# Key differences ahead of the odd head's maximum in a paired attention loop (8 cores, hybrid encoder block)

## Chip, cores and metric

One Trainium2 chip, one program on 8 of its cores. The time is the device time of the slowest core, in microseconds (us). All arithmetic is float32.

## What is computed

One layer of a hybrid encoder on 1024 tokens of width 1024: a bidirectional state-space branch and a latent attention branch, merged by gates, then an MLP. The change touches the attention branch (and, by one semaphore, the state-space branch). Its core:

```python
q = (rms_norm(q_lat, q_a_norm) @ w_q_b).reshape(b, s, 16, 96)
kv = (rms_norm(kv_lat, kv_a_norm) @ w_kv_b).reshape(b, s, 16, 64 + 64)
k_nope, v = jnp.split(kv, [64], axis=-1)
k_full = jnp.concatenate([k_nope, broadcast(k_pe)], axis=-1)     # k_pe: 32 rotary columns, shared by the heads
scores = jnp.einsum('bqhd,bkhd->bhqk', q_full, k_full) * 96 ** -0.5
probs = jax.nn.softmax(scores, axis=-1)
attn = jnp.einsum('bhqk,bkhd->bqhd', probs, v)
y_mla = attn @ w_mla_out
```

## The kernel before

Each core computes 128 query tokens against all 1024 keys, for 16 heads. Every matrix product is made of three matmuls of rounded operands (`three`, lines 204 to 209): an operand is split into a high part, copied and rounded by ScalarE, and a low part, the difference between the value and the high part, taken by VectorE. A weight tile is 128x1024: `w.split_hi` (ScalarE, L193) makes w_hi, `w.split_lo` (VectorE, L197) makes w_lo, and SyncE streams the raw tiles in.

The attention stage goes through eight pairs of heads; pair j has the heads 2j (even) and 2j+1 (odd). The keys of a pair come from the latent by `keys(j, half)` on TensorE, for 512 keys (a half) at a time, both heads together: the even head's 64 rows in the rows 0 to 63 of the PSUM bank ps_k, the odd head's in 64 to 127. From there ScalarE copies each head's rows to kT_hi (`split_k` of ScalarE, L1290) and VectorE takes the difference to kT_lo (`split_k` of VectorE, L1402, through `minus`, L1397). In the calls `split_k(j, half, s)` s is 0 for the even and 1 for the odd head. There is one kT tile pair for even heads and one for odd heads, so the next pair's keys may be written only after this pair's scores of that head are done (the wait on `s_mm`). TensorE's next `keys` waits until both heads' differences of the half before are taken (the wait on `k_lo`), since ps_k is one bank.

Each engine runs its own list in a fixed order; semaphores tie the lists together. For pair j:

- TensorE: scores of the even head, transposes of the last odd head's probabilities (`turn_p`), q of the next pair turned, `keys(j+1, 0)`, scores of the odd head, most of the products with the values of pair j-1 (`probs_v`), `keys(j+1, 1)`, the rest of those products, `turn_p` of the even head.
- ScalarE: copies of the turned probabilities, q, the even head's exponential, the two copies of the first key half of pair j+1, the odd head's exponential, in pairs 1, 2 and 4 (`EARLY`) a weight tile's w_hi, then the copy of the second key half of the even head, the attention outputs, the copies of the turned probabilities, and the second half's copy of the odd head.
- VectorE: `maximum(2j)` (the row maximum, L1410, and its scaling, L1412, which releases the exponential), differences of the turned probabilities and of q, `inverse(2j)` (L1416, the reciprocal of the sum, which waits for the exponential), the even head's key difference of the first half of pair j+1, `maximum(2j+1)`, the odd head's difference, `inverse(2j+1)`, in pairs 1, 2 and 4 the tile's w_lo, and the differences that answer to ScalarE's last four items. In pair 0 both key differences stand ahead of the maximum.
- GpSimd multiplies the probabilities by the reciprocal (L1278).

ScalarE's second copy of a half waits (`k_lo`) until VectorE has taken the first head's difference of that half.

In the state-space stage VectorE masks the edge columns of a small tile in one slot of its schedule (L914 to L916, semaphore `c_joined`) and convolves the tile in the next (L917 to L922).

Of the kernel before, what the change touches and what calls it, by code (L numbers as in the profile page):

```python
# [395 lines left out]
def stage_ssd(nc, ap, keep, sem):  # L396
# [5 lines left out]
    with ExitStack() as ctx:  # L402
# [50 lines left out]
        rows_in, group_in, gate_in = keep["small_in"], [sem(f"group_rows_in{s}") for s in range(2)], sem("gate_bias_in")  # L453
        pad_in, pad_done, conv_done, feat_done = sem("pad_in"), sem("pad_done"), sem("conv_done"), sem("feat_done")
        turned_mm, tok_done, left_done = sem("unit_turned"), sem("tok_done"), sem("left_done")
        c_part, c_joined, c_conv, cT_done, bT_done, z_done = sem("c_cross_copied"), sem("c_parts_joined"), sem("c_conv"), sem("cT_done"), sem("bT_done"), sem("z_done")
        gate_sum, gate_done = sem("gate_sum"), keep["gate_done"]
        dt_in, dt_exp, dt_done, suffix_done = sem("dt_in"), sem("dt_exp"), sem("dt_done"), sem("suffix_done")
        w_mm, w_exp, w_done = sem("state_weights_mm"), sem("state_weights_exp"), sem("state_weights_done")
# [6 lines left out]
        dve_step, conv_step, act_step, lat_done = sem("ssd_dve_steps"), sem("conv_steps"), sem("ssd_act_steps"), keep["lat_done"]  # L466
# [11 lines left out]
        def at(s, offset):  # L478

            g, i = divmod(s - offset, 3)  # L480
            return g if i == 0 and 0 <= g < GROUPS else None
# [241 lines left out]
        def _(dve):  # L723
# [8 lines left out]
            conv_steps = 0  # L732

            def conv(to, source, channels, done):

                nonlocal conv_steps
                ch = channels * (TAPS + 1)
                nc.vector.tensor_scalar(to, source(0), vec[:, ch:ch + 1], vec[:, ch + TAPS:ch + TAPS + 1],  # L738
                                        ALU.mult, ALU.add).then_inc(conv_step, 1)
                conv_steps += 1  # L740
                for k in range(1, TAPS):
                    dve.wait_ge(conv_step, conv_steps)
                    last = nc.vector.scalar_tensor_tensor(out=to, in0=source(k), scalar=vec[:, ch + k:ch + k + 1], in1=to,  # L743
                                                          op0=ALU.mult, op1=ALU.add)
                    if k < TAPS - 1:
                        last.then_inc(conv_step, 1)
                        conv_steps += 1
                last.then_inc(done, 1)
# [114 lines left out]
                    nc.vector.tensor_tensor(y_sum[:], y_sum[:], z_silu[g % 3][:], ALU.mult).then_inc(y_done, 1)  # L863

            def slot(s):
                u = s - 1
                q = (s - UNITS) // 2 - 1
                if s >= UNITS + 2 and s % 2 == 0 and q < GATE_QUARTERS:
# [4 lines left out]
                g = at(s, 7)  # L873
                if g is not None and not in_psum(g):
                    add_states(g, 1, 3)
                g = at(s, 8)
# [12 lines left out]
                if s == 5:  # L889
                    dve.wait_ge(w_exp, 2)  # L890
                    for d in range(2):
                        last = nc.vector.tensor_tensor(w_tab[:, d], w_tab[:, d], dt_tab[:, :, d * HEADS:(d + 1) * HEADS], ALU.mult)
                    chained(last)
                    for d, mask in enumerate((V_MASK_F, V_MASK_B)):
                        last = nc.vector.tensor_tensor(w_tab[:, d], w_tab[:, d],
                                                       vec[:, mask:mask + TT].unsqueeze(2).to_broadcast([P, TT, HEADS]), ALU.mult)
# [12 lines left out]
                g = at(s, 1)  # L909
                if g is not None:  # L910
                    dve.wait_ge(c_part, g + 1)
                    nc.vector.tensor_tensor(c_in[:], own[:, 0:CW], c_in[:], ALU.add).then_inc(left_done, 1)
                    dve.wait_ge(left_done, 2 * g + 1)
                    for cols, mask in ((slice(0, EDGE), V_LEFT), (slice(P + EDGE, CW), V_RIGHT)):  # L914
                        last = nc.vector.tensor_scalar(c_in[:, cols], c_in[:, cols], vec[:, mask:mask + 1], None, ALU.mult)
                    last.then_inc(c_joined, 1)  # L916
                g = at(s, 2)  # L917
                if g is not None:
                    dve.wait_ge(c_joined, g + 1)
                    if g:  # L920
                        dve.wait_ge(cT_done, g)
                    conv(c_sum[:], lambda k: c_in[:, k:k + P], 24 + g, c_conv)  # L922
                g = at(s, 4)
# [12 lines left out]
                g = at(s, 6)  # L936
# [8 lines left out]
                g = at(s, 7)  # L945
                if g is not None and not in_psum(g):
                    add_states(g, 3, 5)
                g = at(s, 8)
# [19 lines left out]
            for s in range(SLOTS):  # L968
                slot(s)
# [176 lines left out]
def stage_attention(nc, ap, keep, sem):  # L1146


    with ExitStack() as ctx:
# [36 lines left out]
        k_mm, k_hi, k_lo = sem("k_mm"), sem("k_hi_done"), sem("k_lo_done")  # L1186
# [19 lines left out]
        def k_count(j, half, s):  # L1206

            return 4 * j + (2 * half + s if j else 2 * s + half) + 1

        def k_bank(j, half):  # L1210
            return ps_s[1][:, 0:HALF] if (j, half) == (0, 1) else ps_k[:]
# [25 lines left out]
        def wait_k(engine, j, half):  # L1237

            if j % 4 == 3 and half == 1:
                engine.wait_ge(w.used, T_K + j // 4 + 1)  # L1240
            else:
                engine.wait_ge(k_mm, 2 * j + half + 1 - j // 4)
# [39 lines left out]
        def _(act):  # L1282
            def split_k(j, half, s):
                wait_k(act, j, half)
                if s == 1:
                    act.wait_ge(k_lo, k_count(j, half, 0))
                if j:
                    act.wait_ge(s_mm, 2 * j - 1 + s)
                hs = slice(half * HALF, (half + 1) * HALF)
                nc.scalar.activation(kT[s][0][0:NOPE, hs], k_bank(j, half)[s * NOPE:(s + 1) * NOPE, :], ACT.Copy).then_inc(k_hi, 1)  # L1290
# [66 lines left out]
            for s in range(2):  # L1357
                for half in range(2):
                    split_k(0, half, s)
            for j in range(PAIRS):  # L1360
                more = j + 1 < PAIRS
# [25 lines left out]
        def _(dve):  # L1387
# [8 lines left out]
            def minus(to, whole, hi):  # L1396
                return nc.vector.tensor_tensor(to, whole, hi.bitcast(F32), ALU.subtract)  # L1397

            def split_k(j, half, s):
                hs = slice(half * HALF, (half + 1) * HALF)  # L1400
                dve.wait_ge(k_hi, k_count(j, half, s))
                minus(kT[s][1][0:NOPE, hs], k_bank(j, half)[s * NOPE:(s + 1) * NOPE, :], kT[s][0][0:NOPE, hs]).then_inc(k_lo, 1)  # L1402

            def split_q(j):
                dve.wait_ge(qt_hi, j + 1)
                minus(qT[j % 2][1][0:QK, :], q_from(), qT[j % 2][0][0:QK, :]).then_inc(qt_lo, 1)

            def maximum(h):
                dve.wait_ge(s_mm, h + 1)
                nc.vector.reduce_max(top[:, h:h + 1], ps_s[h % 2][:], AX.X).then_inc(top_done, 1)  # L1410
                dve.wait_ge(top_done, h + 1)
                nc.vector.tensor_scalar(shift[:, h:h + 1], top[:, h:h + 1], -SM_SCALE, None, ALU.mult).then_inc(shift_done, 1)  # L1412

            def inverse(h):
                dve.wait_ge(exp_done, h + 1)
                nc.vector.reciprocal(rden[:, h:h + 1], den[:, h:h + 1]).then_inc(rden_done, 1)  # L1416

            def split_p(h):
                for b in range(2):
                    dve.wait_ge(pt_hi, 2 * h + b + 1)  # L1420
                    minus(pT_at(h, b, 1), pt_bank(b), pT_at(h, b, 0)).then_inc(pt_lo, 1)

            def split_out(j):
                dve.wait_ge(att_hi, 2 * j + 2)
                for s in range(2):
                    rows = slice(s * VD, (s + 1) * VD)
                    minus(attT[1][rows, j, :], ps_o[rows, s * P:(s + 1) * P], attT[0][rows, j, :]).then_inc(att_lo, 1)
# [17 lines left out]
            for i in range(2 * TT):  # L1445
# [7 lines left out]
                if i == 12:  # L1453
# [3 lines left out]
                    for n, (a, b) in enumerate(((q1, cosine), (q2, sine), (q1, sine), (q2, cosine))):  # L1457
                        last = nc.vector.tensor_tensor(rot[:, n], a, b[:, 0, :].unsqueeze(1).to_broadcast([P, A_HEADS, RH]), ALU.mult)
# [14 lines left out]
            for s in range(2):  # L1473
                for half in range(2):
                    split_k(0, half, s)
            for j in range(PAIRS):
                more = j + 1 < PAIRS
                maximum(2 * j)
                if j:
                    split_p(2 * j - 1)  # L1480
                if more:
                    split_q(j + 1)
                inverse(2 * j)
                if more:
                    split_k(j + 1, 0, 0)
                if j == 0:
                    split_k(j + 1, 0, 1)
                maximum(2 * j + 1)
                if more and j:
                    split_k(j + 1, 0, 1)  # L1490
                inverse(2 * j + 1)
                if j in EARLY:
                    w.split_lo(dve, T_MLA + EARLY[j])
                if more:
                    split_k(j + 1, 1, 0)
                if j:
                    split_out(j - 1)
                split_p(2 * j)
                if more:
                    split_k(j + 1, 1, 1)  # L1500
# [596 lines left out]
```

## Time and profile before

| | |
|---|---|
| median of 3 runs | 779.74 us (778.43, 779.74, 788.27) |
| the profiled execution's own time | 777.82 us |
| its span, slowest core (4) | 776.3 us; all cores 772.7 to 776.3 |
| TensorE matmuls busy | 730.2 us, 94% |
| VectorE busy | 624.1 us, 80% |
| ScalarE busy | 419.8 us, 54% |
| GpSimd busy | 200.6 us, 26% |

The span runs from the first to the last instruction of the slowest core; the time of the execution is 1.5 us longer. Times in rows count from the start of the span. The attention pairs lie between about 540 and 640 us. In a timeline row: start, duration, engine, line, operation, output<-inputs, shapes, number of instructions, and in brackets the engine's idle time ahead of it with what ended it. Matmul durations overlap and their ends are modelled.

### The profile page before, as it was taken

How to read it: one execution, taken by the hardware profiler on the slowest of the kernel's cores; microseconds unless marked ns; L12 is line 12 of the kernel's file. 1: busy time of each engine (PE TensorE's matmuls, PEld its weight loads, DVE VectorE, ACT ScalarE, POOL GpSimd, SP SyncE). 2: the span in 40 equal slices, each digit the busy share in tenths (PEclk: the TensorE clock that was granted, in tenths of full speed). 3: DMA queues.
4: the chain of work that ended last, by engine and by line, in shares of the span. 5: the costliest groups of instructions: out<-in, count | busy, mean ns of one | idle time of the engine just before them, and what ended most of it. 6: DMA issues, size and time to landing. Idle time of an engine off the chain costs nothing. (4 is left out here: it accounts for less than half of the span.)

```text
span 776.3 us, 9951 instructions; the slowest of 8 cores (772.7 to 776.3 us)
## 1 busy us (share of the span) xinstructions
PE 730.2 (94%) x3664; PEld 599.3 (77%) x3664; DVE 624.1 (80%) x805; ACT 419.8 (54%) x600; POOL 200.6 (26%) x272
## 2 busy tenths in 40 slices
PE   2999999999999999999999999998899998699996
PEld 2998878888887887878888666886677786478885
DVE  3747988879799787997878977787787878789986
ACT  5554275544525245252452565865576665487874
POOL 1000303308143181431814584300112112000000
PEclk9999999999999999999999999999999999799998
DMA  8825211221212312253122176749032329679990
GB/s 239 235 91 165 81 57 54 72 92 54 90 40 87 98 54 87 44 146 92 55 90 40 57 205 194 230 139 307 16 114 103 136 82 270 218 217 344 330 327 28
DMA packets 29583, 104.38 MB, mean 134 GB/s; under 512 B 3936, under 2 KB 4320, under 8 KB 29408
## 3 DMA queue, kind: packets, MB, share of 16 engines
q1 hardware_dynamic: 28512, 100.61, 40.4%
q0 software_dynamic: 1024, 3.15, 2.8%
q8 instruction: 29, 0.48, 0.3%
q14 instruction: 18, 0.15, 0.1%
HBM read 102.17 MB, written 1.57 MB: 134 GB/s over the span
## 5 line engine op out<-in xcount | busy, mean ns | idle before, releaser
L197 DVE TENSOR_TENSOR w_lo<-w_raw,w_hi 128x1024 fp32r<-128x1024 f32 x116 | 148.5, 1312 | 57.0 <-ACT w_hi L193 56.2
L207 PE MATMUL proj<-hT,w_hi 128*128 128x512 f32 x384 | 156.8, 408 | 0.0
L208 PE MATMUL proj<-hT,w_hi 128*128 128x512 f32 x384 | 151.6, 395 | 0.0
L209 PE MATMUL proj<-hT,w_lo 128*128 128x512 f32 x384 | 151.1, 393 | 0.0
L193 ACT ACTIVATE w_hi<-w_raw 128x1024 fp32r<-128x1024 f32 x116 | 118.6, 1054 | 59.1 <-PE proj L209 42.7
L743 DVE SCALAR_TENSOR_TENSOR conv_sum<-conv_in,vec,conv_sum 128x1024 f32<-128x1024 f32 x96 | 128.9, 1343 | 3.4
L207 PEld LDWEIGHTS proj<-hT,w_hi 128*128 128x128 f32 x384 | 72.2, 188 | 17.6 <-issue 1.7
L208 PEld LDWEIGHTS proj<-hT,w_hi 128*128 128x128 f32 x384 | 72.3, 188 | 17.2 <-issue 1.7
L209 PEld LDWEIGHTS proj<-hT,w_lo 128*128 128x128 f32 x384 | 72.2, 188 | 16.7
L531 POOL TENSOR_TENSOR conv_in<-conv_in,vec 128x14 f32<-128x14 f32 x48 | 12.2, 253 | 265.8 <-ACT conv_in L638 265.8
L692 ACT ACTIVATE conv_sum<-conv_sum 128x1024 f32<-128x1024 f32 x24 | 25.5, 1062 | 73.1 <-DVE conv_sum L743 72.9
L638 ACT ACTIVATE conv_in<-proj 128x512 f32<-128x512 f32 x48 | 25.9, 593 | 51.5 <-PE proj L209 46.5
L551 POOL TENSOR_TENSOR x_weighted<-x_tok,state_weights_selected 128x256 f32<-128x256 f32 x42 | 48.3, 1183 | 3.1 <-DVE state_weights_selected L899 3.1
L1278 POOL TENSOR_SCALAR probs<-probs,soft_rden 128x1024 f32<-128x1024 f32 x16 | 18.0, 1127 | 115.8 <-DVE soft_rden L1416 115.8
L197 DVE TENSOR_TENSOR w_lo<-w_raw_ahead,w_hi 128x1024 fp32r<-128x1024 f32 x33 | 41.8, 1308 | 2.7 <-ACT w_hi L193 2.5
L838 DVE SCALAR_TENSOR_TENSOR states<-ps_state,vec,states 128x256 f32<-128x256 f32 x72 | 31.4, 478 | 9.5 <-PE ps_state L1074 8.8
L193 ACT ACTIVATE w_hi<-w_raw_ahead 128x1024 fp32r<-128x1024 f32 x33 | 33.1, 1052 | 6.1 <-PE tail_acc L209 5.7
L548 POOL TENSOR_TENSOR x_weighted<-x_tok,state_weights 128x256 f32<-128x256 f32 x28 | 27.6, 1020 | 8.0 <-PE ps_state L1071 8.0
L738 DVE TENSOR_SCALAR conv_sum<-conv_in,vec 128x1024 f32<-128x1024 f32 x24 | 22.0, 918 | 8.1 <-POOL conv_in L533 8.1
L1397 DVE TENSOR_TENSOR kT_lo<-ps_k,kT_hi 64x512 fp32r<-64x512 f32 x30 | 20.6, 688 | 8.0 <-ACT kT_hi L1290 7.4
L993 PEld LDWEIGHTS turned<-ident,conv_sum 128*128 128x128 f32 x192 | 22.4, 140 | 3.3
L993 PE MATMUL turned<-ident,conv_sum 128*128 128x128 f32 x192 | 24.8, 272 | 0.0
(376 smaller groups left out, 1731.5 us busy)
## 6 DMA issues: line engine op xcount, KB each, us to landing
w_raw<-in_stream SPq DMA_DIRECT2D x124, 512.0 KB, 5.3
w_raw_ahead<-in_stream SPq DMA_DIRECT2D x49, 512.0 KB, 8.8
n_x<-in_x SPq DMA_DIRECT2D x8, 512.0 KB, 9.4
group_rows<-in_rows POOLq DMA_DIRECT2D x8, 256.0 KB, 4.9
scratch_y<-y_off POOLq DMA_DIRECT2D x8, 128.0 KB, 2.7
probs<-scratch_y SPq DMA_DIRECT2D x1, 1024.0 KB, 8.8
tail_post_row<-in_rows SPq DMA_DIRECT2D x2, 512.0 KB, 13.8
n_row<-in_rows SPq DMA_DIRECT2D x1, 512.0 KB, 7.9
```

The lines of the kernel that those rows point to most:

```text
L193: self.nc.scalar.activation(self.hi_of(n)[:], self.raw_of(n)[:], ACT.Copy).then_inc(self.hi_done, 1)
L197: self.nc.vector.tensor_tensor(self.lo_of(n)[:], self.raw_of(n)[:], self.hi_of(n)[:].bitcast(F32), ALU.subtract).then_inc(self.lo_done, 1)
L207: pe.matmul(out, a[0], b[0], start=start, stop=False)
L208: pe.matmul(out, a[0], b[1], start=False, stop=False)
L209: return pe.matmul(out, a[1], b[0], start=False, stop=stop)
L548: last = nc.gpsimd.tensor_tensor(heads(xs[pair_of(n) % len(xs)][:, d, :]), heads(x_tok[:, p, :]), per_head(w_tab[:, d, p, group_heads(g)]) ...
L551: last = nc.gpsimd.tensor_tensor(heads(xs_at(n)), heads(x_tok[:, p, :]), per_head(w_sel[:, p, group_heads(g)]), ALU.mult)
L638: nc.scalar.activation(pad[:, h * TT // 2:(h + 1) * TT // 2, EDGE:EDGE + P], proj[(2 * u + h) % 3][:].rearrange("p (t c) -> p t c", t=TT / ...
L692: nc.scalar.activation(acc[u % 2][:], acc[u % 2][:], ACT.Silu).then_inc(feat_done, 1)
L743: last = nc.vector.scalar_tensor_tensor(out=to, in0=source(k), scalar=vec[:, ch + k:ch + k + 1], in1=to, op0=ALU.mult, op1=ALU.add)
L838: last = nc.vector.scalar_tensor_tensor(out=states[:, d, :], in0=product_at(p), scalar=scalar, in1=states[:, d, :], op0=ALU.mult, op1=ALU.add)
L993: last = pe.transpose(turned[:, p * P:(p + 1) * P], acc[u % 2][:, p, :], ident[:])
```

## The change

In the attention stage, for the first half of a next pair's keys (pairs 1 to 7 as j in `split_k`): ScalarE no longer waits for the even head's difference between its two copies. VectorE waits for both copies ahead of the first difference, and takes both differences ahead of the odd head's maximum. The second half of the keys, and pair 0's own keys, keep their waits. In the state-space stage the semaphore `c_joined` is dropped: the mask adds to the counter of the convolution's steps (`conv_step`), and the convolution waits for that counter's value.

```diff
-        c_part, c_joined, c_conv, cT_done, bT_done, z_done = sem("c_cross_copied"), sem("c_parts_joined"), sem("c_conv"), sem("cT_done"), sem("bT_done"), sem("z_done")
+        c_part, c_conv, cT_done, bT_done, z_done = sem("c_cross_copied"), sem("c_conv"), sem("cT_done"), sem("bT_done"), sem("z_done")
...
-                    last.then_inc(c_joined, 1)
+                    last.then_inc(conv_step, 1)
+                    conv_steps += 1
                 g = at(s, 2)
                 if g is not None:
-                    dve.wait_ge(c_joined, g + 1)
+                    dve.wait_ge(conv_step, conv_steps)
...
             def split_k(j, half, s):
                 wait_k(act, j, half)
-                if s == 1:
+                if s == 1 and (j == 0 or half == 1):
                     act.wait_ge(k_lo, k_count(j, half, 0))
...
             def split_k(j, half, s):
                 hs = slice(half * HALF, (half + 1) * HALF)
-                dve.wait_ge(k_hi, k_count(j, half, s))
+                dve.wait_ge(k_hi, k_count(j, half, 1 if j and half == 0 else s))
...
                 inverse(2 * j)
                 if more:
-                    split_k(j + 1, 0, 0)
-                if j == 0:
-                    split_k(j + 1, 0, 1)
+                    for s in range(2):
+                        split_k(j + 1, 0, s)
                 maximum(2 * j + 1)
-                if more and j:
-                    split_k(j + 1, 0, 1)
                 inverse(2 * j + 1)
```

## Rows read from the trace of the kernel before

**Rows 1.** Waits, 556 to 634 us: waiter, waited for, us in total, times, longest

```profile
ACT kT_hi L1290 <- DVE kT_lo L1397: 4.8, 6, 0.8
```

**Rows 2.** Timeline of VectorE in pair 4, slowest core

```profile
596.05 0.68 DVE L1397 TENSOR_TENSOR kT_lo<-ps_k,kT_hi 64x512 fp32r<-64x512 f32 x1 [0.16 <-ACT kT_hi L1290]
596.66 1.20 DVE L1410 TENSOR_REDUCE soft_top<-ps_s 128x1 f32<-128x1024 f32 x1
...
598.08 0.69 DVE L1397 TENSOR_TENSOR kT_lo<-ps_k,kT_hi 64x512 fp32r<-64x512 f32 x1
...
600.27 1.51 DVE L197 TENSOR_TENSOR w_lo<-w_raw,w_hi 128x1024 fp32r<-128x1024 f32 x1 [0.79 <-ACT w_hi L193]
```

**Rows 3.** Timeline of ScalarE in pair 4

```profile
595.44 0.58 ACT L1290 ACTIVATE kT_hi<-ps_k 64x512 fp32r<-64x512 f32 x1
596.82 0.59 ACT L1290 ACTIVATE kT_hi<-ps_k 64x512 fp32r<-64x512 f32 x1 [0.80 <-DVE kT_lo L1397]
598.08 1.11 ACT L1302 ACTIVATE probs<-ps_s,soft_shift 128x1024 f32<-128x1024 f32 x1 [0.67 <-DVE soft_shift L1412]
...
599.19 1.05 ACT L193 ACTIVATE w_hi<-w_raw 128x1024 fp32r<-128x1024 f32 x1
```

**Rows 4.** Timeline of TensorE: last matmul of the odd scores, pairs 1 and 4

```profile
560.13 0.39 PE L209 MATMUL ps_s<-kT_hi,qT_lo 96*128 96x512 f32 x1
...
595.56 0.39 PE L209 MATMUL ps_s<-kT_hi,qT_lo 96*128 96x512 f32 x1
```

**Rows 5.** Timeline of ScalarE and VectorE in pair 3

```profile
586.46 1.12 ACT L1302 ACTIVATE probs<-ps_s,soft_shift 128x1024 f32<-128x1024 f32 x1 [0.68 <-DVE soft_shift L1412]
...
587.70 0.16 DVE L1416 RECIPROCAL soft_rden<-soft_den 128x1 f32<-128x1 f32 x1 [0.55 <-ACT probs L1302]
...
588.90 0.59 ACT L1290 ACTIVATE kT_hi<-ps_k 64x512 fp32r<-64x512 f32 x1 [1.23 <-PE ps_k L209]
589.52 0.68 DVE L1397 TENSOR_TENSOR kT_lo<-ps_k,kT_hi 64x512 fp32r<-64x512 f32 x1 [1.66 <-ACT kT_hi L1290]
```

**Rows 6.** Timeline of VectorE in pair 0, slowest core

```profile
548.75 0.69 DVE L1397 TENSOR_TENSOR kT_lo<-ps_k,kT_hi 64x512 fp32r<-64x512 f32 x1 [0.71 <-ACT kT_hi L1290]
549.47 1.23 DVE L1410 TENSOR_REDUCE soft_top<-ps_s 128x1 f32<-128x1024 f32 x1
```

**Rows 7.** Timeline of TensorE: first scores matmul of pairs 1 and 3

```profile
553.37 0.51 PE L207 MATMUL wide_bank<-kT_hi,qT_hi 96*128 96x512 f32 x1 [2.22 <-DVE kT_lo L1397]
...
578.72 0.50 PE L207 MATMUL wide_bank<-kT_hi,qT_hi 96*128 96x512 f32 x1 [0.49 <-DVE kT_lo L1397]
```

**Rows 8.** Timelines of VectorE: odd maxima, core 1 (pairs 0, 1), core 4 (pair 1)

```profile
548.60 1.23 DVE L1410 TENSOR_REDUCE soft_top<-ps_s 128x1 f32<-128x1024 f32 x1
...
558.19 1.21 DVE L1410 TENSOR_REDUCE soft_top<-ps_s 128x1 f32<-128x1024 f32 x1
...
560.63 1.21 DVE L1410 TENSOR_REDUCE soft_top<-ps_s 128x1 f32<-128x1024 f32 x1
```

**Rows 9.** Stretches: length, busy of PE, PEld, DVE, ACT, POOL, PEclk; cores 0, 6, 1, 7

```profile
550.00:560.00 10.00, 9.69 (x48) 8.43 (x49) 7.95 (x14) 5.90 (x12) 1.48 (x2) 0.83 0.01 3
...
550.00:560.00 10.00, 7.79 (x33) 6.25 (x32) 6.87 (x14) 6.39 (x12) 2.23 (x2) 0.83 0.00 1
...
550.00:560.00 10.00, 7.78 (x48) 6.62 (x46) 8.07 (x16) 7.13 (x14) 2.24 (x2) 1.00 0.01 3
...
550.00:560.00 10.00, 8.11 (x48) 7.04 (x49) 8.36 (x15) 7.18 (x16) 2.24 (x2) 1.00 0.01 3
```

**Rows 10.** Spans of the cores and their mean granted TensorE clock

```profile
core 0: 772.7 us, clock 0.990
...
core 4: 776.3 us, clock 0.989
```

**Rows 11.** Timelines of VectorE: the last even maximum, cores 0 and 4

```profile
625.12 1.23 DVE L1410 TENSOR_REDUCE soft_top<-wide_bank 128x1 f32<-128x1024 f32 x1
...
628.33 1.23 DVE L1410 TENSOR_REDUCE soft_top<-wide_bank 128x1 f32<-128x1024 f32 x1
```

More of the change, by code:

```diff
@@ L865, in slot @@
             def slot(s):
+                nonlocal conv_steps
                 u = s - 1
```

## Prediction

> **What bounds the kernel now.** I read the page first: TensorE and VectorE are both busy for most of the span (table above), so the averages do not decide this case. The change lies in the attention stage, some 100 us long, so I read that stage alone: the chain of waits in order of time, then the timelines of VectorE, ScalarE and TensorE for single pairs of heads. A pair j stands for heads 2j and 2j+1. In that stage the chain is made of VectorE and ScalarE work handed to and fro, and TensorE waits for key differences once or twice a pair. The view of waits shows the hand-over that the change removes: ScalarE's second key copy waits 0.8 us for VectorE's first difference, in six pairs, 4.8 us together [rows 1].
>
> One pair in its order now, pair 4 [rows 2, 3]. ScalarE's exponential of the even head is followed at 595.44 by its copy of the even head's keys (0.58), VectorE's difference of them starts at 596.05 and the odd head's maximum at 596.66, 0.61 later. The odd head's exponential starts at 598.08, 1.42 after the maximum. Behind the maximum, in the shadow of that exponential, VectorE takes the odd head's difference (598.08, 0.69). ScalarE meanwhile copied the odd head's keys at 596.82, next to the running maximum. So the second copy and the second difference, slow as their hand-over looks, lie beside the maximum and the exponential. What matters is when the exponential starts, because the weight tile of this pair stands behind it: ScalarE's w_hi starts 1.11 after it (599.19), VectorE's w_lo is released by that (600.27, 1.51), and the next pair's keys, differences and maximum queue behind w_lo on VectorE. That holds in pairs 1, 2 and 4, the three in EARLY.
>
> In pairs 3, 5 and 6 no weight tile stands there. In pair 3 the exponential of the odd head starts at 586.46; ScalarE's next copy, of the second half of the keys, starts at 588.90 and waits for TensorE's keys, themselves released by the odd head's difference; VectorE follows at 589.52 [rows 5].
>
> **The change, part by part.** The semaphore change in the state-space stage costs nothing: VectorE waits for a mask that it wrote itself a slot earlier, under another counter, and its convolution steps in between were waited for one by one anyway. No instruction is added, so nothing covers it and nothing has to.
>
> ScalarE no longer waits for the even head's difference before the odd head's copy. It still waits for the odd head's scores. Their last matmul in pair 4 starts at 595.56 and takes 0.39, so it ends at 595.95, before the first copy ends at 596.02 [rows 3, 4]. The second copy can start at about 596.05 and end at 596.64, 0.77 us earlier than now.
>
> VectorE now waits for both copies before its first difference: it starts at 596.67 instead of 596.05, +0.62. Then two differences and only then the maximum. From difference to difference I take 0.71 (0.68 and the 0.03 that lie between a copy's end and its follower), from the odd head's difference to the maximum 0.72, which pair 0 shows (548.75 to 549.47) [rows 6], and from the maximum to the exponential 1.45 rather than 1.42, since a maximum behind an odd head's difference lasts 1.23 and not 1.20 [rows 2, 6]. The new exponential starts at 596.67 + 0.71 + 0.72 + 1.45 = 599.55, against 598.08: **1.47 us later**. The lower bound takes both steps at the 0.61 of today's even difference and 1.42 behind: 599.31, or 1.23 later.
>
> The Trainium skill (VectorE: DVE Perf Modes, section "Two Vector instructions with no wait between them") says that an instruction is held until all earlier ones finish if it reads a memory from another start quadrant than the instruction before it. By it the difference that starts at PSUM row 64 is held behind the one at row 0, and the maximum at row 0 behind that one, so both steps are the long ones and the sum is 1.47; were neither held it would be 1.23. The one step of the two that the trace has, 0.72 against 0.61, agrees [rows 2, 6].
>
> What this does pair by pair. Pairs 1, 2, 4: the whole 1.47 passes through w_hi, w_lo and what is queued behind them; 3 x 1.47 = 4.4. Pairs 3, 5, 6: the odd head's difference ends 0.69 earlier (597.39 instead of 598.08 as a start, in pair 4's clock), so TensorE's keys, for which ScalarE waits now, come 0.69 earlier; but ScalarE's next copy stands behind the exponential, which ends later. In pair 3: 586.46 + 1.47 + 1.11 = 589.04 against 588.90, +0.14 [rows 3, 5]; three times, 0.4. The early keys are worth nothing. Pair 0 has its order already (both differences ahead of the maximum); only the copy comes sooner, 0.1 gained at the most. GpSimd's normalizing of the odd head comes 1.47 later everywhere, but the transposes that need it stand behind the next pair's scores on TensorE, which come later still. Together 4.7.
>
> On a core whose TensorE clock fell ahead of pair 1 there is more. The slowest core's odd scores in pair 1 end at 560.13 + 0.39 = 560.52 [rows 4], and the second copy must now wait for them; in an undisturbed pair it would start 0.61 ahead of today's maximum (560.63), at 560.02 [rows 8]. That is 0.5 more, and the sum on that core is 5.2.
>
> **The clock.** Ahead of pair 1 TensorE waits 2.22 us for a difference (553.37) [rows 7]. All eight cores have that wait, at most 0.01 us shorter. The mean granted clock from 550 to 560 us is 0.83 on five of them (0 and 3 to 6: part of that stretch at 1.2 GHz) and 1.00 on three (1, 2 and 7: 2.4 GHz throughout) [rows 9]. The price: from pair 0's odd maximum to pair 1's, core 1 takes 9.59 us (548.60 to 558.19) and the slowest core 11.16 (549.47 to 560.63) [rows 6, 8], 1.5 us. The change makes such a wait in pairs 1, 2 and 4. At the end of pair 2 TensorE has done its transposes and waits 0.49 for a difference before the next scores at 578.72 [rows 7]. Now it starts the burst ahead of that wait (keys, products, transposes) 0.69 earlier and its release comes 1.47 later, so it waits 0.49 + 0.69 + 1.47 = 2.65 us, three times, longer than the 2.22 that let five cores of eight fall. And the ScalarE copy that now waits for the odd scores leaves only 0.1 us of slack for a slower TensorE. I take two falls at 1.5 on the slowest core: 3.0.
>
> The Trainium skill (TensorE: Matmul & The Clock Gate, section "HAM oscillation — how this bites in real kernels") describes bursts of matmuls that each start cold after a wait between them. By it all three would pay, 4.5 in place of 3.0; five of eight cores in pair 1 agree with it and three do not [rows 9].
>
> **Does the rest absorb it?** The eight cores enter the tail at different times. Core 0 starts its last even maximum at 625.12 and ends at 772.7, 147.6 later; core 4 at 628.33 and 776.3, 148.0 later [rows 10, 11]. Being 3.2 us late bought nothing back. I let all of it through.
>
> **The sum.** 5.2 + 3.0 = 8.2 us. The profiled execution took 777.8 us outside its span of 776.3; the three runs have a median of 779.7, and the two close together (778.4 and 779.7) a mean of 779.1. On that I put the sum: 787.3 us.
>
> **The rivals.**
> *The order costs, the clock holds* (chance 0.22). The three new waits do not let the clock fall, or it falls where nothing waits for it. Then 4.7 to 5.2, so 784.1. For it: three cores of eight held at 2.22. Against it: 2.65 is longer.
> *The removed hand-over wins* (0.06): faster. If the odd maximum came less than 0.69 later than now, the early keys in pairs 3, 5 and 6 would be what counts: 3 x 0.69 = 2.1 gained and nothing lost elsewhere, 777.0. It turns at a maximum at 597.35 in pair 4, and I find 598.10. It would need ScalarE's exponential not to be what the weight tile waits for.
> *The tail or the idle time absorbs most of it* (0.07): weight transfers issued relative to fixed points would be further ahead, and 0 to 3 us remain, 780.6. Against it stand the two cores above.
> *The clock falls in all three pairs and a fall costs more than 1.5 because the copy now hangs on the scores* (part of the forecast, its upper end): 5.2 + 3 x 1.5 = 9.7, 788.8.
> The forecast, slower by about 1% with one to three falls, has 0.62; the remaining 0.03 is for what I do not see.
>
> **How the numbers follow.** The lowest end of the first rival is 3 x 1.23, less 0.1 in each of pairs 3, 5, 6 and in pair 0: 3.3, so 782.4. The upper end is 788.8 and I add 1.5 for runs that differ by as much (778.4 to 779.7) and a dearer fall. The range 782.0 to 790.5 leaves out the rivals of gain and of absorption and a little above. 2% is 15.6 us here, about what a measurement of this kernel can tell from no change; no sum comes near it, so within 2% has 0.94. Slower by over 2% (0.05) needs disturbed cores or five or more dear falls; faster 0.01.
>
> **What would show it.** In the profile after: ScalarE's two key copies 0.6 apart with no wait for VectorE between them; VectorE idle some 0.6 more ahead of the even difference, and two differences, then the maximum, in pairs 1 to 6; the wait of the reciprocal for the odd exponential, now 0.55 [rows 5], 0.7 longer; pairs 1, 2 and 4 longer by 1.5 at full clock and 3, 5 and 6 by 0.1; waits of TensorE of 2.6 us ahead of the scores of pairs 2, 3 and 5, with matmul spacing doubled behind some. I am wrong if the pairs in EARLY don't lengthen, if 3, 5 and 6 shorten, or if the time from the last maximum to the end shrinks.

## The result and the profile after

The changed kernel takes 788.8 us (median of 20 runs, 786.3 at the least) against 780.1 for the kernel before (median of 20, 777.9 at the least): a ratio of 1.0111, with a 95% interval of 1.0095 to 1.0127. It is slower by 8.7 us. The profiled execution took 789.5 us. (Some runs of most kernels are disturbed and take 8 to some 80 us longer; the ratios leave them out.)

The spans of the cores and their granted clock, all eight; of before, two stand in [rows 10]:

```profile
core 0: 785.1 us, clock 0.983
core 1: 776.5 us, clock 0.990
core 2: 787.9 us, clock 0.982
core 3: 785.8 us, clock 0.982
core 4: 787.6 us, clock 0.983
core 5: 783.7 us, clock 0.983
core 6: 785.3 us, clock 0.987
core 7: 781.7 us, clock 0.990
```

Core 1 runs the same instructions as core 2 and ends 11.4 us ahead of it. Of that, 5.2 us are there when the two start their first even maximum (541.17 and 546.35), 1.5 come behind the last one, and 4.7 arise between the two. Those 4.7 are the second half of the story.

First the order. VectorE and ScalarE in pair 4 of the slowest core (2), the rows that answer to [rows 2, 3]. The first fence is VectorE's timeline:

```profile
605.28 1.41 DVE L1399 TENSOR_TENSOR kT_lo<-ps_k,kT_hi 64x512 fp32r<-64x512 f32 x2 [0.78 <-ACT kT_hi L1292]
606.72 1.23 DVE L1412 TENSOR_REDUCE soft_top<-ps_s 128x1 f32<-128x1024 f32 x1
...
609.40 0.16 DVE L1418 RECIPROCAL soft_rden<-soft_den 128x1 f32<-128x1 f32 x1 [1.27 <-ACT probs L1304]
610.35 1.50 DVE L197 TENSOR_TENSOR w_lo<-w_raw,w_hi 128x1024 fp32r<-128x1024 f32 x1 [0.78 <-ACT w_hi L193]
611.78 0.67 DVE L1399 TENSOR_TENSOR kT_lo<-ps_k,kT_hi 64x512 fp32r<-64x512 f32 x1
```

and the second ScalarE's:

```profile
604.05 1.20 ACT L1292 ACTIVATE kT_hi<-ps_k 64x512 fp32r<-64x512 f32 x2
608.17 1.11 ACT L1304 ACTIVATE probs<-ps_s,soft_shift 128x1024 f32<-128x1024 f32 x1 [2.92 <-DVE soft_shift L1414]
609.27 1.04 ACT L193 ACTIVATE w_hi<-w_raw 128x1024 fp32r<-128x1024 f32 x1
```

Both copies run in a row and both differences too. But from the first copy to the odd exponential it is now 4.12 us (604.05 to 608.17) where it was 2.64 (595.44 to 598.08) [rows 3]: 1.48 later. ScalarE waits 2.92 us for the maximum instead of 0.67, and VectorE waits 1.27 for the exponential instead of 0.55, since it has nothing left to put into that shadow (the time in which it must wait for the exponential anyway). The weight tile follows the exponential as before.

Then the clock. TensorE's first scores matmul of pair 2 on core 0, the answer to [rows 7], and the clock in 2 us stretches around it (columns: stretch, length, busy PE, PEld, DVE, ACT, POOL, PEclk, DMA share, GB/s):

```profile
567.95 0.80 PE L207 MATMUL wide_bank<-kT_hi,qT_hi 96*128 96x512 f32 x1 [2.52 <-DVE kT_lo L1399]
```

```profile
564.00:566.00 2.00, 1.42 (x13) 1.18 (x11) 0.37 (x2) 2.00 (x4) 0.90 (x1) 1.00 0.26 41
566.00:568.00 2.00, 0.06 (x1) 0.06 (x1) 2.00 (x3) 1.78 (x6) 0.22 (x1) 0.92 0.91 356
568.00:570.00 2.00, 2.00 (x5) 1.62 (x6) 1.91 (x5) 0.57 (x1) 0.00 (x0) 0.50 0.99 385
570.00:572.00 2.00, 2.00 (x10) 1.70 (x9) 1.55 (x2) 0.23 (x1) 0.00 (x0) 0.50 0.01 4
572.00:574.00 2.00, 2.00 (x8) 1.78 (x7) 1.74 (x5) 1.74 (x4) 0.00 (x0) 0.50 0.00 0
574.00:576.00 2.00, 2.00 (x9) 1.56 (x8) 0.43 (x2) 1.16 (x3) 1.12 (x1) 0.88 0.00 0
```

TensorE finishes its transposes, waits 2.52 us, and when its work comes the clock is at 1.2 GHz, through scores, transposes and most of the keys (in finer stretches, from 567.7 to 574.5 us). The maxima show what that costs. The starts of VectorE's odd maxima on core 0 (pairs 0 to 2) and on core 1 (the same):

```profile
550.58 1.23 DVE L1412 TENSOR_REDUCE soft_top<-ps_s 128x1 f32<-128x1024 f32 x1
...
562.16 1.23 DVE L1412 TENSOR_REDUCE soft_top<-ps_s 128x1 f32<-128x1024 f32 x1
...
578.68 1.23 DVE L1412 TENSOR_REDUCE soft_top<-ps_s 128x1 f32<-128x1024 f32 x1
```

```profile
546.39 1.23 DVE L1412 TENSOR_REDUCE soft_top<-ps_s 128x1 f32<-128x1024 f32 x1
...
557.98 1.23 DVE L1412 TENSOR_REDUCE soft_top<-ps_s 128x1 f32<-128x1024 f32 x1
...
571.54 1.23 DVE L1412 TENSOR_REDUCE soft_top<-ps_s 128x1 f32<-128x1024 f32 x1
```

From pair 1 to pair 2 core 0 takes 16.52 us and core 1 13.56. The table has these distances between odd maxima for all pairs, each time the smallest that any core shows. On that core the clock does not fall there, so the table shows the order by itself. The last column is the distance from the first to the last even maximum; after, no core is free of falls, and 87.4 is core 1's 88.9 less its one fall of about 1.5:

| from pair to pair, us | 0-1 | 1-2 | 2-3 | 3-4 | 4-5 | 5-6 | 6-7 | first to last even |
|---|---|---|---|---|---|---|---|---|
| before | 9.6 | 12.2 | 12.2 | 11.6 | 12.2 | 11.6 | 10.6 | 82.6 |
| after | 11.6 | 13.6 | 13.6 | 11.7 | 13.6 | 11.7 | 9.2 | 87.4 |

(6-7 is shorter because the last pair has no next keys, so its maximum is no longer held up.) The order costs 4.8 us. On top come the falls. They stand behind 17 of the 24 new waits (three on each of eight cores): 12 cost about 1.5 us and 5 about 3. In pair 0, whose wait of 2.2 us is the old one, the clock fell on five cores before and on four after, there by 1.6 on three and 3.2 on core 2. Core 2 takes 93.6 from the first to the last even maximum, 6.2 more than 87.4: 3.2 in pair 0 and twice 1.5 behind the new waits. Core 4 of before took 84.1, of which 1.5 was its one fall. That makes 9.5 us more in the pairs. The spans of these two cores differ by 11.6; the other 2.1 are there ahead of the first even maximum (546.35 against 544.20), a start that varies by 3.6 between the cores of before alone.

### The profile page after: what moved, and what is told of

It reads as the page before. It is cut to its first block and busy times, and to the rows that moved or that the text cites. A ratio compares the mean times of both kernels' runs of the same rounds, so it can differ in the third digit from the quotient of the medians.

```text
span 787.9 us, 9951 instructions; the slowest of 8 cores (776.5 to 787.9 us)
## 1 busy us (share of the span) xinstructions
PE 735.0 (93%) x3664; PEld 604.0 (77%) x3664; DVE 625.1 (79%) x805; ACT 418.6 (53%) x600; POOL 200.7 (25%) x272
## 5 line engine op out<-in xcount | busy, mean ns | idle before, releaser
L531 POOL TENSOR_TENSOR conv_in<-conv_in,vec 128x14 f32<-128x14 f32 x48 | 12.2, 254 | 266.6 <-ACT conv_in L638 266.6
L1399 DVE TENSOR_TENSOR kT_lo<-ps_k,kT_hi 64x512 fp32r<-64x512 f32 x30 | 20.6, 687 | 11.1 <-ACT kT_hi L1292 10.6
L1312 ACT ACTIVATE pT_hi<-ps_pt 128x512 fp32r<-128x512 f32 x32 | 17.7, 595 | 14.1 <-PE ps_pt L1556 13.8
```

## The experiments

Each is compared with the kernel before on its own chip, as a ratio with its 95% interval.

**The free copy alone.**

```diff
-                if s == 1:
+                if s == 1 and (j == 0 or half == 1):
                     act.wait_ge(k_lo, k_count(j, half, 0))
```

> The kernel before with one part of the change alone: ScalarE's second key copy no longer waits for VectorE's first difference; VectorE's order stays. Theory (the place of the maximum decides): the copy moves from beside the maximum to ahead of it and nothing waits for it, so the distances of the odd maxima stay 12.2 us in pairs with a weight tile and 11.6 without, and the time stays within 1 us of before, 779 to 781. Rival (the hand-over costs): the 4.8 us of that wait come back, at least in part, 775 to 778.

Measured: 0.9992 (0.9981 to 1.0003). The distances are those of before to 0.02 us. In pair 4 ScalarE copies both heads in a row, and VectorE's row sequence does not move: difference, maximum, exponential at 2.65 us behind the first copy. Core 0:

```profile
594.32 1.20 ACT L1290 ACTIVATE kT_hi<-ps_k 64x512 fp32r<-64x512 f32 x2
...
596.97 1.11 ACT L1302 ACTIVATE probs<-ps_s,soft_shift 128x1024 f32<-128x1024 f32 x1 [1.44 <-DVE soft_shift L1412]
```

The 4.8 us of waiting in [rows 1] cost nothing that the distances show, and by the interval 1.5 us at the most.

**The order alone.**

```diff
                 if more:
-                    split_k(j + 1, 0, 0)
-                if j == 0:
-                    split_k(j + 1, 0, 1)
+                    for s in range(2):
+                        split_k(j + 1, 0, s)
                 maximum(2 * j + 1)
-                if more and j:
-                    split_k(j + 1, 0, 1)
```

> The kernel before with the order alone: both differences ahead of the odd maximum, every wait as it was (ScalarE's second copy waits for the first difference). Theory: the exponential starts about 1.5 us later in each of pairs 1, 2 and 4, TensorE waits 2.5 us before the scores of the pairs behind them and its clock falls there, so about the time of the change, 786 to 790. Rival (VectorE's wait for both copies is what costs): 780 to 782.

Measured: 1.0116 (1.0088 to 1.0143, three runs), the loss of the whole change. Where no clock falls the distances are 13.6 and 11.7 again. With the old hand-over kept, the exponential stands 4.17 us behind the first copy, 0.05 worse than with the new waits (pair 4 of core 2):

```profile
596.53 0.58 ACT L1290 ACTIVATE kT_hi<-ps_k 64x512 fp32r<-64x512 f32 x1
...
600.70 1.12 ACT L1302 ACTIVATE probs<-ps_s,soft_shift 128x1024 f32<-128x1024 f32 x1 [2.21 <-DVE soft_shift L1412]
```

So the order is enough to explain the loss; that the two waits of the change add something to it or take something from it is not seen.

**The waits alone.** The edit is that of the first run, and on VectorE:

```diff
-                dve.wait_ge(k_hi, k_count(j, half, s))
+                dve.wait_ge(k_hi, k_count(j, half, 1 if j and half == 0 else s))
```

> The kernel before with the two waits of the change and not its order: ScalarE's second copy is free, VectorE's first difference waits for both copies, then the odd maximum, then the second difference. Theory: the maximum comes 0.62 us later, in pair 1 about 1.1 since the scores end late there, so 0.6 us in each of pairs 1, 2 and 4 and 0.5 more, 2.3 us; TensorE's wait grows from 0.5 to 1.1 us only and its clock does not fall more often than before: 781 to 783. Rival (the waits cost, not the order): 786 or more.

Measured: 1.0067 (1.0040 to 1.0094), 5.2 us, more than either theory said. The distances without a fall are 10.7, 12.8, 12.9, 12.2, 12.8, 12.2 and 10.6: 0.62 more in all pairs from 1 to 6, also in the three without a tile, and 1.2 more from pair 0 to 1. I had forgotten that with the second difference still behind the maximum the next keys also come 0.62 later, and in pairs 3, 5 and 6 they are what ScalarE waits for. In the change itself those keys come 0.69 earlier, which is why there these pairs cost only 0.07. First to last even maximum without a fall: 86.8, 4.2 more than before. The clock falls in pair 0 on four cores, by 1.6 on three and by 3.1 on core 0. Cores 2 and 3 cannot be read this way: their clock is low well ahead of the pairs too (0.95 from 300 to 500 us, 1.00 on the others).

**The waits of TensorE filled.** In the changed kernel, ahead of the scores of pairs 1, 2, 3 and 5:

```diff
                 more = j + 1 < PAIRS
+                if j - 1 in (0, 1, 2, 4):
+                    pe.wait_ge(exp_done, 2 * j - 1)
+                    for _ in range(8):
+                        pe.matmul(ps_s[0][:, 0:HALF], latT[0][:, 0, 0:P], latT[0][:, 0, 0:HALF], start=True, stop=True)
                 scores(2 * j)
```

> The changed kernel with eight extra matmuls of 512 columns (about 1.9 us at 2.4 GHz) where TensorE otherwise waits, ahead of the scores of pairs 1, 2, 3 and 5; their result is overwritten by those scores. Theory (the order costs 4.8 us, the rest of the loss is the lower clock): the granted clock stays at 1.00 through the attention stage on all cores, the distance from the first to the last even maximum is 87.4 us on every core (82.6 of an undisturbed core of before, plus 4.8), and the time is 782 to 785. Rival (the lower clock is a by-product that costs nothing): 788 to 790, or longer by the extra matmuls.

Measured: 783.5 us, 1.0054 (1.0037 to 1.0071). The fill and the wait that is left on core 0, and that core's clock in the attention stage, which is 1.00 on all eight (0.93 to 0.99 in the changed kernel):

```profile
564.35 2.09 PE L1662 MATMUL wide_bank<-latT_hi 128*128 128x512 f32 x8
567.15 0.50 PE L207 MATMUL wide_bank<-kT_hi,qT_hi 96*128 96x512 f32 x1 [0.71 <-DVE kT_lo L1399]
```

```profile
536.00:650.00 114.00, 105.56 (x602) 86.94 (x600) 85.62 (x147) 69.16 (x130) 18.02 (x16) 1.00 0.33 109
```

First to last even maximum: 87.3 to 87.4 us on every core. The distances of the table's second row hold on all eight. So with more work on TensorE the kernel is 4.4 us faster than the change (1.0111 less 1.0054, of 780; the intervals make that good to about 1.8): that is what all falls of the changed kernel cost, and 4.2 is left over the kernel before. But one of the four filled waits is pair 0's, which the kernel before has too, with its own falls. Filled there alone, it brings 1.9 us (next run). With both kernels filled, the difference is 6.1 us (1.0054 against 0.9976, good to 1.5) and the share of the clock that the change adds about 2.6, a small difference of such numbers. The 4.8 of the distances lie inside the first of these intervals.

**The same fill in the kernel before**, ahead of pair 1's scores only (`if j - 1 in (0,)`).

> The kernel before with eight extra matmuls of 512 columns (about 1.9 us) in TensorE's one long wait of the pair loop, the 2.2 us ahead of pair 1's scores; their result is overwritten by those scores. Theory (the fall of the clock there costs 1.5 us on the cores where it happens): no core falls, the odd maxima of pairs 0 and 1 are 9.6 us apart on all eight (11.1 on five of them before), and the time is 0.5 to 1.5 us under before, 778. Rival (a lower clock there hides behind VectorE): no difference.

Measured: 0.9976 (0.9966 to 0.9986), 1.9 us faster. On seven cores 9.6 us from pair 0 to 1; on core 7 it is 10.5 and the clock still falls (0.90 over 545 to 562 us), behind the other wait of pair 0, the 1.5 us ahead of the first transposes.

**The tile ahead of the exponential**, in the changed kernel:

```diff
-                exp(2 * j + 1)
                 if j in EARLY:
                     w.split_hi(act, T_MLA + EARLY[j])
+                exp(2 * j + 1)
...
-                inverse(2 * j + 1)
                 if j in EARLY:
                     w.split_lo(dve, T_MLA + EARLY[j])
+                inverse(2 * j + 1)
```

> The changed kernel with the weight tile of pairs 1, 2 and 4 moved: w_hi on ScalarE and w_lo on VectorE ahead of the odd exponential and its reciprocal, where both engines now wait. Theory (the change costs what it does because the tile stands behind the late exponential): the distances behind pairs 1, 2 and 4 fall from 13.6 us to the 11.7 of pairs without a tile, TensorE's 2.5 us waits shrink to under 1.3 and its clock does not fall there, and the time is 778 to 781, at or under before. Rival (the late maximum itself costs, through something else than the tile): 784 or more.

Measured: 0.9997 (0.9982 to 1.0012): no loss against the kernel before is left. The 13.6 become 11.7 on all cores and no clock falls from pair 1 on; first to last even maximum 81.7 where none falls at all, under the 82.6 of before. In pair 4 of core 2 both halves of the tile lie in what was waiting (ScalarE's w_hi at 597.50, VectorE's w_lo under the exponential), and VectorE goes from the reciprocal to the next keys:

```profile
597.50 1.05 ACT L193 ACTIVATE w_hi<-w_raw 128x1024 fp32r<-128x1024 f32 x1
...
600.40 1.22 DVE L197 TENSOR_TENSOR w_lo<-w_raw,w_hi 128x1024 fp32r<-128x1024 f32 x1
600.53 1.12 ACT L1304 ACTIVATE probs<-ps_s,soft_shift 128x1024 f32<-128x1024 f32 x1 [1.98 <-DVE soft_shift L1414]
...
601.76 0.16 DVE L1418 RECIPROCAL soft_rden<-soft_den 128x1 f32<-128x1 f32 x1
```

The late maximum costs what it does because the tile stands behind it: with the tile out of the way, and in the pairs that have none, it costs 0.07 us. Part of the time won is a gain of the tile's new place itself (11.7 against the 12.2 of before); what that place would bring in the order of before was not run.

**The opposite order**, in the kernel before, with the free copy of the first run:

```diff
-                if more:
-                    split_k(j + 1, 0, 0)
-                if j == 0:
-                    split_k(j + 1, 0, 1)
                 maximum(2 * j + 1)
-                if more and j:
-                    split_k(j + 1, 0, 1)
+                if more:
+                    for s in range(2):
+                        split_k(j + 1, 0, s)
```

> The opposite order: in every pair VectorE takes the odd maximum first, then both key differences; ScalarE's second copy is free. Theory (the start of the odd exponential decides in the pairs with a weight tile): the exponential starts 0.6 us earlier than before, pairs 1, 2 and 4 shorten by about 0.5 us each, 3, 5 and 6 stay (the keys are released 0.1 later), pair 0 gains some 0.5 and its long wait of TensorE shrinks, so its clock falls on fewer cores: 776 to 778.5. Rival (the differences are what TensorE waits for, and they come no earlier): 779 to 781.

Measured: 0.9952 (0.9932 to 0.9972), 3.7 us faster than before, on two runs only, and a little faster than expected. All distances from 1-2 to 5-6 are 11.5 to 11.6; first to last even maximum 80.5 on six cores, 81.7 on the two whose clock falls in pair 0. In pair 4 of core 3 the maximum starts 0.54 us behind the first copy instead of 1.22 [rows 2, 3], the differences follow in the exponential's shadow, and that starts 1.99 behind the copy (2.64 before):

```profile
594.85 1.20 ACT L1290 ACTIVATE kT_hi<-ps_k 64x512 fp32r<-64x512 f32 x2
...
595.39 1.23 DVE L1410 TENSOR_REDUCE soft_top<-ps_s 128x1 f32<-128x1024 f32 x1
...
596.72 1.40 DVE L1397 TENSOR_TENSOR kT_lo<-ps_k,kT_hi 64x512 fp32r<-64x512 f32 x2
596.84 1.11 ACT L1302 ACTIVATE probs<-ps_s,soft_shift 128x1024 f32<-128x1024 f32 x1 [0.80 <-DVE soft_shift L1412]
```

**The opposite order with w_hi ahead of the exponential** (the ScalarE half of the tile edit above).

> Maximum first, then both differences, ScalarE's second copy free, and w_hi ahead of the odd exponential on ScalarE (w_lo stays behind the reciprocal). Theory: the exponential would start 0.6 us earlier but for w_hi (1.05 us), which takes the 0.8 us that ScalarE waits for it, so it starts about as before; w_lo no longer waits for w_hi, which takes 0.8 us off pairs 1, 2 and 4 and leaves them with the 11.6 us of the others: 775.5 to 777.5. Rival (w_hi ahead delays the exponential more than it saves): 779 or more.

Measured: 0.9993 (0.9962 to 1.0024), no gain. The distances are those of the run before (11.6 in all pairs, 80.5 on seven cores): with the exponential early the tile was no longer what the pairs wait for, so there was nothing to take off, and my 0.8 us a pair were wrong. This ratio, of ten runs, lies above that of the opposite order, of two, but their intervals touch (0.9962 to 0.9972), so that the two kernels differ is not shown. The pairs are alike, except that core 1 of the profiled execution lost 4 us to a fall from pair 0 to 1 (15.4 instead of 11.4).

**The opposite order with both waits of pair 0 filled** (five matmuls each, ahead of the first transposes and of pair 1's scores).

> Maximum first (as in the run with the opposite order), with five extra matmuls of 512 columns in each of the two waits of TensorE in pair 0: 1.45 us ahead of the first transposes and 1.40 us ahead of pair 1's scores. Their results are overwritten. Theory (both gains are real and independent): the clock holds on all eight cores, the distance from the first to the last even maximum is 80.5 us on all, and the time is 4 us under before, 774 to 776. Rival (what is gained in the pairs is waited for again in the tail): 777 or more.

Measured: 0.9954 (0.9940 to 0.9967, four runs), 3.6 us faster. Seven cores stand at 80.5 to 80.6, one at 81.3. There the clock fell at 543.6 us, ahead of both filled waits, so it did not hold on all eight. That the fill brings something on top of the order is not seen: the two intervals cover each other. The opposite order is the best version found, by these six runs 0.5% under the kernel before and 1.6% under the change; the ten runs with w_hi ahead, whose pairs are alike, do not confirm the 0.5%.

**The semaphore part alone** (the first three hunks of the diff).

> The kernel before with the semaphore part of the change alone (the mask of the state-space stage counted with the convolution's steps). Theory: nothing waits for it, within 1 us of before, 778 to 780. Rival (the stage is touched): the start of the first maximum moves on all cores by the same amount and the time with it.

Measured: 0.9989 (0.9977 to 1.0002). Nothing that can be told from noise. The distances are those of before, and the first even maximum starts at 542.0 to 546.1 us on its cores against 541.8 to 545.6 in the run with the free copy alone, which lacks this part. One core is of use further down: on core 6 the clock is at 1.2 GHz from about 553.5 to 560.3 us, pair 0 to 1 takes 12.62 instead of 9.58, and in pair 1 the second copy waits for the scores:

```profile
562.35 0.60 ACT L1292 ACTIVATE kT_hi<-ps_k 64x512 fp32r<-64x512 f32 x1 [0.89 <-PE ps_s L209]
```

## Why the prediction came out as it did

787.3 us were forecast, with 782.0 to 790.5; 788.8 were measured. The mechanism was the forecast one: a later odd exponential in the pairs with a tile, and longer waits of TensorE that let its clock fall. The terms of its sum were off in both directions, so that the total came this close is in part luck.

*The exponential 1.47 later*: 1.48 measured. *What passes on in pairs with a tile*: 1.47 forecast, 1.35 to 1.40 measured. The missing 0.1 lies behind w_lo. The next difference starts 1.43 us after it (610.35 to 611.78); before it was 1.55, from 600.27 [rows 2] to

```profile
601.82 0.68 DVE L1397 TENSOR_TENSOR kT_lo<-ps_k,kT_hi 64x512 fp32r<-64x512 f32 x1
```

The Trainium skill (VectorE: DVE Perf Modes, section "Two Vector instructions with no wait between them") has an instruction held when the last instruction that read PSUM started at another quadrant. By it the difference at row 0 was held behind w_lo while the last PSUM reader was the odd head's difference at row 64, and is not now, where it is the maximum at row 0. I applied the rule to the two new steps, where it was right (1.41 for two differences, 1.44 from the first to the maximum), and overlooked this third place. In the opposite order, where the odd head's difference is again the last to read PSUM, the same step takes 1.53 (599.03 to 600.56 on core 3).

*Pairs without a tile, 0.14*: 0.07 measured; the early keys are worth nothing, as said.

*The late scores of pair 1, 0.5, on a core whose clock has fallen*: wrong in its condition. On core 1 of after, with the clock at 2.4 GHz, the second copy also waits for them:

```profile
554.75 0.59 ACT L1292 ACTIVATE kT_hi<-ps_k 64x512 fp32r<-64x512 f32 x1
...
555.91 0.60 ACT L1292 ACTIVATE kT_hi<-ps_k 64x512 fp32r<-64x512 f32 x1 [0.57 <-PE ps_s L209]
```

The distance 0-1 grows by 2.0 on every core whose clock holds there, in the run with the waits filled on all eight, 0.55 more than the 1.45 of the late maximum. I had taken 560.52 from a fallen core and not looked where the copy stands on a core at 2.4 GHz. There, too, the scores end 1.1 us behind the start of the first copy (556.96 and 558.02 on core 1 of before), where the second copy would start 0.6 behind it. The order together: 5.2 forecast, 4.8 measured.

*The clock, two falls at 1.5, 3.0*: this is the term that was too small. The falls happen, behind waits of 2.51 to 2.55 (2.65 forecast), 17 times in 24: three on four cores, two on core 2, one on three cores. But 5 of the 17 cost about 3 us and not 1.5: the slow stretch then covers scores, transposes and most of the keys, so these keys and the odd scores are late, and ScalarE's copies wait for them. I had put a dearer fall down to the change, because the second copy now hangs on the scores. That is not borne out: the run with the semaphore part alone, in the old order, has a fall of 3.0 us and the same wait of the copy. Before, I had only falls of 1.5 in pair 0 to read the price from. On the slowest core, 2, the two falls behind new waits cost the forecast 3.0; what was not in the sum is that its fall in pair 0, behind the old wait, cost 3.2 and not 1.5. There 9.5 us came in the pairs where 8.2 were forecast. Filling the waits gave back 4.4 us, against 1.9 in the kernel before. The example of bursts that each start cold, which the prediction takes from the Trainium skill (TensorE: Matmul & The Clock Gate, section "HAM oscillation — how this bites in real kernels"), has waits of about 3 to 5 us between them, longer than these, so that all three would pay by it was too much said; all three did on four cores of eight.

*The tail absorbs nothing*: right. From the last even maximum to the end it takes 146.5 to 148.0 us on all cores, as before.

The rivals: that the clock holds is refuted by the falls behind new waits on all eight cores, that the hand-over wins by the run with the free copy alone, and absorption by the tail's length.

## What to carry to other kernels

A hand-over between two engines that shows as a wait may lie in the shadow of something longer; ask what the new order puts ahead of the instruction that releases the longest wait. Here the maximum releases an exponential behind which a weight tile, the next keys and TensorE's next burst stand, so the cheapest place for two differences is behind it, and moving them ahead costs 1.4 us in each pair with a tile. Before making TensorE wait 2.5 us instead of 0.5, price its clock: here filling the waits gave back 4.4 us of a kernel that had lost 8.7.

## What the runs showed of the hardware that I had not expected

A fall of the clock can cost twice what another does: 1.5 us or 3.0 behind waits of the same 2.5 us, depending on whether the stretch at 1.2 GHz ends with the transposes behind the scores (584.7 to 588.1 us on core 0, in pair 3) or runs on through the keys (567.7 to 574.5, in pair 2). And useless matmuls in the waits made the changed kernel 0.6% faster.

Where VectorE's w_lo and GpSimd's multiplication, both on SBUF alone, run at the same time, the one that starts later takes longer and the other keeps its time. In the changed kernel w_lo starts 0.69 us behind GpSimd and takes 1.50; under the exponential, away from GpSimd, 1.22. In the run with the opposite order and w_hi ahead it starts 0.18 us before GpSimd and keeps its 1.21, while GpSimd takes 2.02 instead of 1.13. So it is in all 24 such places of each of these runs (core 1 of the last):

```profile
598.84 1.21 DVE L197 TENSOR_TENSOR w_lo<-w_raw,w_hi 128x1024 fp32r<-128x1024 f32 x1
599.02 2.02 POOL L1278 TENSOR_SCALAR probs<-probs,soft_rden 128x1024 f32<-128x1024 f32 x1 [2.01 <-DVE soft_rden L1416]
```
